# Moving the first norm's shift and scale to TensorE, loaded in column halves, with six projections split by k

## The diff under test

The shift and scale of the first norm (the first 2048 columns of w_ada) are now computed on TensorE, with the 32 times repeated column of c as the weights, four column groups of 32 at once, in two halves of 512 shift and 512 scale columns. Each half has a part of six k tiles and a part of two. The bias arrives as eight broadcast loads. VectorE and ScalarE share the scaling of hT, two k tiles each per half. The last piece of w_in is loaded in halves by k, x is loaded ahead of w_ada, dt is made in four column groups, and the first six projections run over k tiles 0 to 3 and then 4 to 7, into six PSUM banks. The other 4096 columns of w_ada stay on VectorE, now as two groups of 2048 columns, each cut by k into 3, 3 and 2 tiles, taken in the order 0, 1, 3, 2, 4, 5. Slots and the order of loads change accordingly.

```diff
-LOADS = [(A, 0, 0), (A, 1, 1), (A, 2, 2), (I, 3, 3), (A, 3, 1), (I, 2, 0), (A, 4, 2), (I, 1, 1), (A, 5, 2),
-         (I, 0, 3), (A, 6, 2), (O, 0, 0), (S, 0, 1), (A, 7, 2), (O, 1, 3)]
+LOADS = [(H, 0, 0), (H, 1, 1), (I, 3, 3), (H, 2, 2), (H, 3, 1), (I, 2, 0), (A, 0, 1), (A, 1, 2), (I, 1, 3),
+         (I, 0, 1), (A, 3, 0), (A, 2, 2), (O, 0, 3), (A, 4, 0), (A, 5, 2), (O, 1, 1), (S, 0, 0)]
+FIRST_K = [(0, 6), (6, 8)]
+ADA_ORDER = [0, 1, 3, 2, 4, 5]
+ADA_COLS = 2 * D
+ADA_K = [(0, 3), (3, 6), (6, 8)]
...
+            act.wait_ge(xnT_ready, 4)
+            for half in range(2):
...
+                act.wait_ge(ab1_ready, half + 1)
+                for k in (4 * half + 1, 4 * half + 3):
+                    act.activation(hT[:, k, :], hT[:, k, :], ACT.Identity, bias=AB1[:, KD + k:KD + k + 1],
+                                   scale=AB1[:, k:k + 1]).then_inc(h1_odd, 1)
...
-            ada(0)
...
-            ada(1)
-            ada(2, first_columns=True)
...
+            dve.wait_ge(bias1_in, 16 * 8)
+            for half in range(2):
+                dve.wait_ge(ada_used, 2 * half + 2)
+                dve.tensor_tensor(mod1[:, half, :], PS[:, 1 - half, 0:256], bias1[:, half, :], ALU.add).then_inc(mod1_ready, 1)
...
-            ada(2)
-            ada(3)
             for b in CONVS[0:3]:
                 conv(b)
-            ada(4)
-            for b in CONVS[3:6]:
+            ada(0)
+            for b in CONVS[3:8]:
                 conv(b)
...
-            for b in CONVS[6:8]:
-                conv(b)
-            ada(5)
+            ada(1)
...
-            ada(6)
+            ada(3)
...
+            ada(2)
             dve.wait_ge(ystd_ready, 1)
...
-            ada(7)
+            ada(4)
+            ada(5)
...
+            def ada_rows(half, part_no):
+
+                j = 2 * half + part_no
+                k0, k1 = FIRST_K[part_no]
+                pe.wait_ge(first_in[j], 32)
+                for k in range(k0, k1):
+                    for g in range(4):
+                        m = pe.matmul(PS[32 * g:32 * g + 32, 1 - half, 0:256], ccol[:, k:k + 1].to_broadcast([P, 32]),
+                                      first_w(j)[:, k - k0, g // 2, 256 * (g % 2):256 * (g % 2) + 256],
+                                      start=(k == 0), stop=(k == KD - 1))
+                m.then_inc(ada_used, 1)
...
+            def project_half(q, half):
+                for k in range(4 * half, 4 * half + 4):
+                    mm = pe.matmul(PS[:, proj_bank(q), 0:TOK], w3[:, k, (ORDER[q] % 6) * P:(ORDER[q] % 6) * P + P],
+                                   hT[:, k, :], start=(k == 0), stop=(k == KD - 1))
...
+            ada_rows(0, 0)
+            ada_rows(0, 1)
+            pe.wait_ge(col_ready, 1)
+            mod_cols(0)
+            dt_rows(0)
+            for q in range(3):
+                project_half(q, 0)
+            ada_rows(1, 0)
+            project_half(3, 0)
+            ada_rows(1, 1)
+            project_half(4, 0)
+            mod_cols(1)
+            project_half(5, 0)
+            dt_rows(1)
...
             pe.wait_ge(y_used, CBLK)
-            for r in range(6):
+            for r in range(4):
                 mod_rows(r)
...
+                    if (t, h) == (0, 1):
+                        for r in range(4, 6):
+                            mod_rows(r)
```

More of the change, by code:

```diff
@@ L71 @@
 POS_OF = [p for q in range(NE) for p in range(NPOS) if q in EXPERTS[p]]
-SLOT, USE = [2, 0, 3, 4, 1], [1] * NSLOT
+SLOT, USE = [2, 1, 3, 4, 0], [1] * NSLOT
 for q in range(NSLOT, NE):
@@ L81 @@
 NCOL = 4
+MODCOL = 256
 SLOT_COL = 256
@@ L88 @@
 R_END = R_NM + KD
-A, I, O, S = "ada", "in", "out", "shared"
-LOADS = [(A, 0, 0), (A, 1, 1), (A, 2, 2), (I, 3, 3), (A, 3, 1), (I, 2, 0), (A, 4, 2), (I, 1, 1), (A, 5, 2),
-         (I, 0, 3), (A, 6, 2), (O, 0, 0), (S, 0, 1), (A, 7, 2), (O, 1, 3)]
-FIRST_SLOT = 2
+A, I, O, S, H = "ada", "in", "out", "shared", "first"
+LOADS = [(H, 0, 0), (H, 1, 1), (I, 3, 3), (H, 2, 2), (H, 3, 1), (I, 2, 0), (A, 0, 1), (A, 1, 2), (I, 1, 3),
[4 more added lines that the diff above has]
+ADA_K = [(0, 3), (3, 6), (6, 8)]
 OUT_K = [(0, 6), (6, 8)]
@@ L98 @@
 ORDER = [21, 22, 23, 18, 19, 20, 16, 17, 12, 13, 14, 15, 8, 9, 10, 11, 6, 7, 4, 5, 2, 3, 0, 1]
-FIRST = 2 * D - 2 * PIECE
 CONVS = [5, 6, 7, 2, 3, 4, 0, 1]
@@ L103, with n_dmas @@
 QB = 5
-def n_dmas(what):
-    return 3 if what == S else 1
+def n_dmas(n):
+    what, j, _ = LOADS[n]
+    return 3 if what == S else 0 if what == H or (what, j) == (I, 3) else 1
 def slot_of(n):
@@ L115, in loaded_count @@
 def loaded_count(n):
-    return 16 * sum(n_dmas(what) for what, _, s in LOADS[:n + 1] if s == slot_of(n))
+    return 16 * sum(n_dmas(m) for m in range(n + 1) if slot_of(m) == slot_of(n))
 def build(nc, x, c, w_ada, b_ada, norm_mix_g, w_in, conv_a_w, ssm_conv_w, ssm_conv_b, ssm_dt_bias,
@@ L177, in build @@
         spare = sb("spare", [P, 2])
+        lastcols = sb("lastcols", [P, NH])
         pick = sb("pick", [P, NE - FIXED + 1], BF16)
@@ L205, in build @@
         RSB = Ef[:, CBLK * TOK:CBLK * TOK + 2 * TOK].rearrange("p (b n) -> p b n", b=2)
-        DTROW = Ef[0:NH, 0:TOK]
         AB = MOD[:, 0:TT * NH * P].rearrange("p (t h n) -> p t h n", t=TT, h=NH)
-        brow = ring[0:1, 3, 0:6 * D]
+        mod1 = Ef[:, 0:512].rearrange("p (h n) -> p h n", h=2)
+        bias1 = Ef[:, 512:1024].rearrange("p (h n) -> p h n", h=2)
+        dtrow = Ef[:, 1024:1024 + TOK]
         o[0] = 0
@@ L257, in build @@
         x_in = sem("x_in")
[L258 to L261, removed]
+        ada_used = sem("ada_used")
+        mod1_ready = sem("mod1_ready")
+        bias1_in = sem("bias1_in")
+        first_in = [sem(f"first{j}_in") for j in range(4)]
+        in3_in = [sem(f"in3_half{j}_in") for j in range(2)]
+        ident_ready = sem("ident_ready")
         small_issued = sem("small_issued")
         bada_in = sem("bada_in")
-        bias_in_mod = sem("bias_in_mod")
         ccol_in = sem("ccol_in")
@@ L284, in build @@
         h1_ready = sem("h1_ready")
+        h1_odd = sem("h1_odd")
+        ab1_ready = sem("ab1_ready")
         dtrow_ps = sem("dtrow_ps")
@@ L390, in ada_w, with first_w @@
         def ada_w(n):
-            return ring[:, slot_of(n), 0:KD * PIECE].rearrange("p (k n) -> p k n", k=KD)
+            k0, k1 = ADA_K[LOADS[n][1] % 3]
+            return ring[:, slot_of(n), 0:(k1 - k0) * ADA_COLS].rearrange("p (k n) -> p k n", n=ADA_COLS)
+        def first_w(j):
+            k0, k1 = FIRST_K[j % 2]
+            c0 = (k1 - k0) * D * (j // 2) if j % 2 else 0
+            s = slot_of(load_no(H, j))
+            return ring[:, s, c0:c0 + (k1 - k0) * D].rearrange("p (k s n) -> p k s n", k=k1 - k0, s=2)
         def load_no(what, j):
@@ L435, in gather_steps, with proj_bank @@
             return pairs[:n // 2], pairs[n // 2:]
+        def proj_bank(q):
+            return 1 if q == QB else 2 + q % QB
         def xt_bank(n):
@@ L464, in _, with load_in3 @@
             sp.dma_start(ccol[:], c[0].rearrange("(p k) -> p k", p=P)).then_inc(ccol_in, 16)
-            sp.dma_start(brow, b_ada[0:1, :]).then_inc(bada_in, 16)
-            user = {3: (bias_in_mod, 2)}
-            nada = nin = 0
+            sp.dma_start(X[:], x[0].rearrange("(t p) d -> p t d", p=P)).then_inc(x_in, 16)
+            def load_in3(half):
+                k0, k1 = 4 * half, 4 * half + 4
+                sp.dma_start(ring[:, slot_of(load_no(I, 3)), 0:KD * LASTP].rearrange("p (k n) -> p k n", k=KD)[:, k0:k1, :],
+                             w_in[0, :, PIECE * 3:PIECE * 3 + LASTP].rearrange("(k p) n -> p k n", p=P)[:, k0:k1, :]
+                             ).then_inc(in3_in[half], 16)
@@ L468, in _ @@
+            user = {}
+            nin = 0
             for n, (what, j, s) in enumerate(LOADS):
-                if s in user:
+                if s in user and what != H:
                     sp.wait_ge(*user[s])
[L471 to L483, removed]
-                        sp.wait_ge(small_issued, 1)
+                if what == H:
+                    user[s] = (ada_used, 4 if j % 2 else j + 1)
+                    half, (k0, k1) = j // 2, FIRST_K[j % 2]
+                    for sc in range(2):
+                        c0 = D * sc + 512 * half
+                        sp.dma_start(first_w(j)[:, :, sc, :],
+                                     w_ada[0, :, c0:c0 + 512].rearrange("(p k) n -> p k n", p=P)[:, k0:k1, :]
+                                     ).then_inc(first_in[j], 16)
+                    if j == 1:
+                        sp.wait_ge(small_issued, 1)
+                    if j == 3:
+                        load_in3(1)
+                elif what == A:
+                    user[s] = (ada_acc, ADA_ORDER.index(j) + 1)
+                    c0, (k0, k1) = 2 * D + ADA_COLS * (j // 3), ADA_K[j % 3]
+                    sp.dma_start(ada_w(n), w_ada[0, :, c0:c0 + ADA_COLS].rearrange("(p k) n -> p k n", p=P)[:, k0:k1, :]
+                                 ).then_inc(loaded[s], 16)
@@ L487, in _ @@
```

(147 more changed lines are left out.)

## What the kernel has to compute

```python
mod = jnp.dot(c, w_ada) + b_ada                       # (1, 6*1024)
sh1, sc1, g1, sh2, sc2, g2 = jnp.split(mod, 6, axis=-1)
h = rms_norm(x, norm_mix_g) * (1 + sc1) + sh1
proj = h @ w_in                                       # 1024 x 3080
cb, cc, cu, z, xbc, dt_raw = jnp.split(proj, cuts, axis=-1)
y_a = short_conv_mixer(cb, cc, cu, conv_a_w)
y_b = ssd_mixer(z, xbc, dt_raw, ...)                  # softplus(dt), conv, silu, chunked scan
x = x + g1 * (jnp.concatenate([y_a, y_b], axis=-1) @ w_out)
h = rms_norm(x, norm_ffn_g) * (1 + sc2) + sh2
x = x + g2 * moe_ffn(h, w_router, ...)                # top 8 of 64 experts, one shared expert
out = rms_norm(x, norm_final_g)
```

## The kernel as it stood

| What | Before |
| --- | --- |
| median of 3 runs | 706.55 us (706.5 to 706.93) |
| the profiled execution's own time | 708.67 us, span 706.9 us |
| TensorE busy (matmul) | 642.9 us, 91% |
| VectorE busy | 293.1 us, 41% |
| ScalarE busy | 130.7 us, 18% |
| DMA mean rate | 355 GB/s, 250.72 MB |
| chain that ended last | PE 67%, DVE 17%, DMA 12% |

### Profiler output for the unedited kernel

One profiled execution on the slowest core, in us unless ns is written; L12 is line 12 of the kernel. 1 busy time (PEld: TensorE's weight loads), 2 busy tenths in 40 slices (PEclk: granted clock), 3 DMA queues, 4 the chain that ended last, 5 costly groups with the idle time before them and its releaser, 6 DMA issues.

```text
span 706.9 us, 11349 instructions
## 1 busy us (share of the span) xinstructions
PE 642.9 (91%) x4206; PEld 374.9 (53%) x4206; DVE 293.1 (41%) x775; ACT 130.7 (18%) x278; POOL 43.4 (6%) x223
## 2 busy tenths in 40 slices
PE   0469999999998899999999999999999999997882
PEld 0448886854544555556545565455554555553440
DVE  4649996778274233231332313323233232331115
ACT  3501123031320111111111111111111111111112
POOL 7000000000201000000000000000000000000000
PEclk9999999999999999999999999999999999999997
DMA  7998699724029999999999999999999999999951
GB/s 232 395 386 313 246 353 373 292 108 178 1 86 424 420 421 421 419 421 420 420 421 418 423 420 420 422 420 422 420 419 420 420 420 420 421 420 420 420 228 61
DMA packets 46010, 250.72 MB, mean 355 GB/s; under 512 B 4673, under 2 KB 7809, under 8 KB 20993
## 3 DMA queue, kind: packets, MB, share of 16 engines
q1 hardware_dynamic: 44434, 248.59, 86.6%
q10 hardware_dynamic: 1520, 1.39, 0.6%
HBM read 248.91 MB, written 1.05 MB: 354 GB/s over the span
## 4 chain that ended last, share of the span: by engine, by line
PE 67%; DVE 17%; DMA 12%; issue 1%; ACT 1%; ACTq 1%; SPq 0%; DVEq 0%
PE PS L1529 10%; PE PS L1525 9%; PE PS L1535 9%; PE PS L1508 8%; DVE MOD L871 7%; DMA ring<-in_we_up_dram 7%; PE PS L1583 5%; DMA ring<-in_w_ada_dram 5%; PE PS L1561 5%; PE PS L1557 5%; PE PS L1566 4%; PE PS L1579 2%; PE PS L1544 2%; PE PS L1325 1%; PE PS L1471 1%
## 5 line engine op out<-in xcount | busy, mean ns | idle before, releaser
L1167 DVE SCALAR_TENSOR_TENSOR arena<-arena,gate,PS 128x128 f32<-128x128 f32 (+1 forms) x48 | 17.9, 373 | 176.6 <-ACT arena L786 176.6
L1529 PE MATMUL PS<-ring,arena 128*64 128x256 f32 x736 | 88.4, 391 | 0.0
L1325 PE MATMUL PS<-hT,ring 128*128 128x256 f32 x384 | 84.8, 380 | 0.0
L1325 PEld LDWEIGHTS PS<-hT,ring 128*128 128x128 f32 x384 | 72.5, 190 | 11.1 <-issue 1.6
L1178 DVE TENSOR_TENSOR YLO<-PS,YHI 128x512 fp32r<-128x512 f32 x57 | 39.4, 691 | 93.3 <-ACT YHI L797 93.3
L871 DVE SCALAR_TENSOR_TENSOR MOD<-ring,ccol,MOD 128x768 f32<-128x768 f32 (+2 forms) x72 | 66.9, 930 | 13.1 <-ACT MOD L664 6.7
L1535 PE MATMUL PS<-ring,arena 128*32 128x256 f32 x1024 | 64.4, 403 | 7.5 <-DMA ring<-in_we_up_dram 7.5
L1508 PE MATMUL PS<-G,H2HI 128*128 128x256 f32 (+1 forms) x256 | 69.5, 307 | 1.3 <-ACT arena L777 0.7
L1525 PE MATMUL PS<-ring,arena 128*128 128x512 f32 x144 | 66.4, 612 | 0.6 <-issue 0.6
L1529 PEld LDWEIGHTS PS<-ring,arena 128*64 128x64 f32 x736 | 49.6, 134 | 31.7 <-issue 2.1
L797 ACT CAST YHI<-PS 128x512 fp32r<-128x512 f32 x57 | 33.5, 587 | 169.3 <-PE PS L1561 79.7
(11 more groups left out here) (255 smaller groups left out, 623.5 us busy)
## 6 DMA issues: line engine op xcount, KB each, us to landing
ring<-in_we_gate_dram SPq DMA_DIRECT2D x64, 1024.0 KB, 18.1
ring<-in_we_up_dram SPq DMA_DIRECT2D x64, 1024.0 KB, 20.7
ring<-in_we_down_dram SPq DMA_DIRECT2D x64, 1024.0 KB, 19.3
ring<-in_w_ada_dram SPq DMA_DIRECT2D x5, 3072.0 KB, 11.4
ring<-in_w_in_dram SPq DMA_DIRECT2D x3, 3072.0 KB, 18.0
ring<-in_w_ada_dram SPq DMA_DIRECT2D x4, 1536.0 KB, 15.8
ring<-in_w_out_dram SPq DMA_DIRECT2D x1, 3072.0 KB, 18.7
ring<-in_w_ada_dram SPq DMA_DIRECT2D x1, 2048.0 KB, 26.0
```

Of the source, the lines that this page charges most:

```text
L1325: mm = pe.matmul(PS[:, 2 + q % QB, 0:TOK], w[:, k, (m % 6) * P:(m % 6) * P + P], hT[:, k, :], start=(k == 0), stop=(k == KD - 1))
L1529: m = pe.matmul(PS[64 * c:64 * c + 64, 6, 0:FE].rearrange("p (a n) -> p a n", a=2), xt[:, k, :], gu_cols(w[0], k, c), start=(k == 0), stop ...
```

## Timing with the edit

The edit hardly moved the run time (-0.38%).

| What | Before | After |
| --- | --- | --- |
| median of 7 runs each | 706.58 us (706.0 to 707.48) | 704.76 us (703.25 to 705.16) |
| ratio to before, 95% interval | | 0.9962 (0.9951 to 0.9974) |
| span of the profiled execution | 706.9 us | 703.4 us |
| VectorE busy | 293.1 us | 262.1 us |

What follows compares the result with a forecast made beforehand. It took VectorE, last link before the residual, to bound the mixer half and so the expert stream. A start 6.5 us earlier plus some 3 us less waiting gave 9.5 us: 697.0 us, 8 in 10 between 691.5 and 702.0.

Steps and rivals of the forecast that it cites:

- the loads land near 43.5 us and the softplus chain starts near 46.5 us: Start of the mixer half: about 14 MB of loads land near 43.5 us; softplus follows near 46.5 us, 6.5 us earlier.
- the 55.5 us of the forecast: First six projections: half done while loads land, so TensorE leaves them near 55.5 us, where before it was 70 us.
- the gain is the earlier start of VectorE's work: VectorE's work after the first norm's shift and scale stays about 96 us; its earlier start, less new idle time, is the gain.
- a start 6.5 us earlier: The softplus chain on VectorE starts near 46.5 us in place of 52.99 us.
- some 3 us less waiting: VectorE waits less for later projections and a short ada group fills the square root wait: some 3 us more gain.
- work behind the start that stays as long as it was: What follows on VectorE is as long as before, about 96 us of work.
- The term for the tail: End of the mixer half: VectorE's last ada group ends near 156.5 us in place of 166.1 us, 9.5 us earlier.
- The end moves with the opening of the expert stream: Past roughly 205 us expert weights stream at about 420 GB/s; the end moves one for one with the mixer half's end.
- The wait ahead of the row sums: VectorE gets to the row sums before TensorE and waits about 7 us.
- The short ada group fills the wait for the square root: On VectorE the short ada group fills the square root wait, part of some 3 us more gain.
- The danger named, large ada groups that come late: Two 3 MB transfers each 8 us late would push VectorE past 168 us and the kernel to about 710 us.

## Looking back

### Why the prediction was wrong: the start it added up came later, not earlier

**Faster, but by 2.7 us and not by 9.5.** The time went from 706.58 to 704.76 us, ratio 0.9962 (0.9951 to 0.9974).

**The main cause: ScalarE issued the bias loads ahead of the norm.** The forecast took the landing of the loads, near 43.5 us, as what sets the start, and put what ScalarE does in its order of program at nothing, without a reason. Eight new loads of 32 KB took it 11.29 us to issue, until 17.79 us, with x landed at 6.4 us and the norm, its transposes and all matmuls behind it waiting. With these eight issues moved to SyncE and nothing else, the kernel took 701.11 us, ratio 0.9891 (0.9866 to 0.9917), 0.7% better than the change as it was made; a second kernel with the same move, and with TensorE's idle time filled by matmuls whose result nobody reads, had 0.9924 (0.9908 to 0.9939), 0.4% better. In the profiled execution the move alone let the first six projections end at 60.61 in place of 63.79 us and the stream of expert weights open 2.7 us earlier. The forecast had that opening 9.5 us earlier than before, and the changed kernel had 3.77: so by the traces the bias loads are about half of the 5.7 us that were missing. The ratios of the two kernels put them at 5.0 and 2.7 us.

**The step "the loads land near 43.5 us and the softplus chain starts near 46.5 us" failed for what follows the loads, not for the loads.** The last of them landed at 44.8 us (issued at 30.84 us, 14.0 us to landing). That this came out near is in part luck: the three parts named add up to 12.6 MB (1.0, 8.4 and 3.2) and not to 14, but other loads shared the time, and 14.84 MB had moved by 45 us. With the projections unsplit, TensorE used the last half of hT and of the weights at 45.16 us, so the data were there by then. In the kernel as changed, TensorE reaches that point at 52.15 us, after an unbroken queue of ada rows and half projections from 35.83 us on; the chain starts at 55.09 us, later than the 52.99 us of before. The forecast let the half projections run for nothing while loads land. Even with the bias loads moved, the six projections end at 60.61 us and not at the 55.5 us of the forecast: the first ada columns land at 22.4 us, and TensorE, idle for 5.0 us ahead of them, runs their matmuls at a granted clock of 0.50 (6.40 us; 3.66 us at 1.00). How this rest divides is read from traces only; filling the idle time brought the end to 59.57 us, but no gain in the time of the kernel.

**The step "the gain is the earlier start of VectorE's work" was wrong.** VectorE follows TensorE's projections. With the projections unsplit, its softplus chain started 4.7 us earlier, it then waited 9.8 us for TensorE, and the kernel took 709.63 us, ratio 1.0033 (1.0014 to 1.0052). So the split is what makes the change pay: it is worth 3.9 us at the end of the six projections (63.79 against 67.72 us) and 0.7% of the time, although it delays dt.

The forecast's sum on VectorE had three terms: a start 6.5 us earlier, some 3 us less waiting, and work behind the start that stays as long as it was. None came so. The start was 2.1 us later; from there to the residual VectorE was idle for as long as before (19.2 and 19.1 us); and its work there fell from 94.0 to 87.0 us, as the accumulations behind the start became 37.6 us from 44.6 (the forecast kept about 44). The residual's 4.9 us are the difference of the 7.0 and the 2.1, so that the sum had the right sign is luck. What came earlier is TensorE: its first six projections end 6.6 us earlier (the forecast had 14.5, and used them only as a reason for less waiting), and VectorE, which waits 7.27 us for it at the row sums, is through there 7.3 us earlier.

**The term for the tail.** TensorE's last projection ends 8.4 us earlier than before (138.2 against 146.6 us) and VectorE's last ada group starts 8.4 us earlier, but the expert stream opens only 3.77 us earlier. Two paths lose the rest, and they end within 1 us of each other. On VectorE the last ada group is 11.89 us in place of 8.39. On TensorE the output matmuls now wait 4.78 us for the last output weights and then run for 3.5 us at a granted clock of 0.55, and the four matmuls for the rows of the second shift and scale, which need that last ada group, stand between two groups of them (1.88 us). With the output weights loaded ahead of the last ada group, the output matmuls began 3.2 us earlier, TensorE then waited 3.82 us for VectorE, and the ratio stayed at 0.9961. The forecast had VectorE as the last link before the residual, and left out the output weights and the four matmuls.

**What held.** The end moves with the opening of the expert stream: span less opening is 500.0 us before and 500.3 after. The wait ahead of the row sums was put at about 7 us and measured 7.27. The short ada group fills the wait for the square root (5.22 us before, 0.44 after). The danger named, large ada groups that come late, did not come: the idle time in front of them is 0.5 us in all.

### What to carry to other kernels

Count DMA issues as work of the engine that makes them, at the price that the trace shows at that point of the program, and keep them off an engine whose next operation opens the critical path. When loads no longer set the start, add up the in-order queue of the engine that follows: a chain that starts earlier on another engine gains nothing if it then waits for that queue. A long transfer in the chain that ended last is worth shortening only if the engine behind it does not stand next for somebody else.

### What the runs showed of the hardware that was not expected

The price of an issue: ScalarE's first small loads took 0.31 to 0.74 us each, the last of them, of 32 KB as well, 0.65 us. The eight bias loads right behind took 1.41 us each (11.29 / 8), and on SyncE 1.45 us each (11.57 / 8), with 3 MB or more of ada columns being issued ahead of them or beside them. What sets it was not tried.

TensorE's clock after a wait: with the bias loads on SyncE it was idle for 5.0 us, and the next 5.6 us went by at a granted clock of 0.50, the lower of its two levels, 1.2 of 2.4 GHz. With the output weights loaded first it was idle for 3.82 us, and the four matmuls behind took 3.65 us where the changed kernel needs 1.88. The changed kernel itself pays this once, behind the 4.78 us for which it waits for the output weights: its first 32 output matmuls took 15.67 us, and 14.01 us where that wait was 1.67 us. The stretches from the end of the wait, with the output weights first and in the changed kernel:

```profile
161.20:165.00 3.80, 3.80 (x5) 1.65 (x6) 2.74 (x4) 0.70 (x2) 0.00 (x0) 0.55 1.01 429
```

```profile
146.50:150.00 3.50, 3.42 (x5) 1.45 (x6) 3.32 (x8) 0.00 (x0) 0.00 (x0) 0.55 0.00 0
```

So an early start that ends in a wait costs twice, in the wait and in the slow matmuls after it. The Trainium skill, "TensorE: Matmul & The Clock Gate", section "HAM oscillation — how this bites in real kernels", tells the same of bursts of matmuls between waits for DMA: the next burst starts at the lower clock. These stretches agree, the first of the two shown behind a wait for VectorE.

The figure for the clock has to be read beside the durations: the changed kernel's 16 transposes, behind 16.40 us in which TensorE was idle, took 421 ns each in a stretch whose granted clock is given as 1.00, and 272 ns each where the ada matmuls ran ahead of them.
